# Routing inside the out-projection, and expert weights split in 2048-wide pieces, in a hybrid decoder layer on one core

## The chip, the cores and the metric

The kernel runs on one core of one Trainium2 chip. The metric is the device time of one execution in microseconds (us). Three runs of the kernel before took 1309.32, 1311.73 and 1313.95 us; the median is 1311.73 us.

## The reference, cut to what matters

One decoder layer on 1024 tokens of width 1024, everything in float32. The mixer half (a gated linear recurrence and an RG-LRU) ends in an out-projection; its result, normed and scaled, is added to x and gives x1. The second half is a mixture of experts:

```python
logits_g = h @ w_rg + b_rg                       # 4 groups, top 1
gate_g   = max(softmax(logits_g))
sel      = logits_e of the chosen group          # 8 experts, top 2
p_e      = softmax(sel)
w_tok    = top_v / sum(top_v) * gate_g
y        = (silu(x @ w1[e]) * (x @ w3[e])) @ w2[e]
out      = x1 + gt2 * rmsnorm(sum over the token's two experts of w_tok * y)
```

h is the normed, shifted and scaled x1. There are 32 experts with w1 and w3 of 1024 x 512 and w2 of 512 x 1024, so an expert holds 6.3 MB of weights. Every expert runs on one block of up to 128 of its tokens; a further block is needed only for an expert with more than 128.

## The kernel before, in words

Each engine's program is written out by hand, in the order in which it runs, with counting semaphores between engines; no scheduler moves anything.

**Out-projection and tail of the mixer.** Eight tiles of 128 tokens. `mix(i)` is 48 matmuls of 128 x 512 on TensorE (three products of high and low halves, L1379 to L1381). ScalarE then squares and takes the root (L762, L763), VectorE makes x1 (L1108 to L1112), ScalarE squares x1 (L767), VectorE makes the tile h2 of h (L1114 to L1119), POOL stores it to `h_rows` in DRAM, TensorE transposes it (L1563, eight of 128 x 128), ScalarE evacuates (L756), TensorE makes the 36 logits (L1569, eight matmuls, each two passes). TensorE's order in the loop is `h2_transposes(i)`, `mix(i + 2)`, `logits(i)`.

**Routing.** After the last logits VectorE works on all eight tiles at once (L1146 to L1200): bias, maxima, Exp on ScalarE, one-hots of group and experts, the tokens' weights, a one-hot of 32 experts for each token. TensorE adds them up into ranks (L1591 to L1593). VectorE then turns ranks and counts into a slot and a block for every token, overflow blocks among them (L1209 to L1239), and makes one-hots a_oh and b_oh (L1248 to L1250), from which TensorE builds the table of token numbers with 16 matmuls (L1596). VectorE reads it (L1260 to L1264) and sets `route_ready`.

**Experts.** POOL gathers the 128 rows of a block by the table (L539). TensorE transposes them (L1605, eight), ScalarE and VectorE make a high part x_hi and a low part x_lo (L777, L1269). Each 2 MB of weights (w1, w3 or w2) lies in one of six slots. ScalarE copies a quarter, 128 x 1024, to w_hi (L784), VectorE subtracts to get w_lo (L1127), TensorE multiplies (24 matmuls of 128 x 512 for each 2 MB). There are four w_hi and four w_lo buffers, and ScalarE may write one when TensorE has finished the piece four before. Between the two hidden products stand the four transposes of the gated hidden rows `sil` (L1621). SyncE loads a slot anew when VectorE has split all of it (it waits on `lo_ready`). The result y is evacuated half by ScalarE (L796), half by VectorE (L1282), and POOL scatters it to DRAM (L544). TensorE runs hidden(w1[b]), transposes of sil(b-1), hidden(w3[b]), transposes of x(b+1), down(w2[b-1]).

In DRAM `w1_v = w1.rearrange("e (k p) c -> e p k c", p=P)`: a partition holds rows k*128 + p, so a partition's share of 2 MB is eight runs of 2 KB (w1, w3) or four of 4 KB (w2).

One line of the routing is needed below, because its first operand is read with 32 bytes from one element to the next, while that of L1154 is read in order, both over 128 x 256 elements:

```python
L1154 dve.tensor_tensor(lge, lge, emax.to_broadcast([P, NT, NG, EPG]), ALU.subtract)
L1175 dve.tensor_tensor(picked, lge.rearrange("p t g e -> p t e g"), ohg.unsqueeze(2).to_broadcast(...), ALU.mult)
```

L1014 (`qo, qo, fo` in the mixer) reads and writes 128 x 512 elements that lie 8 bytes apart, L1278 multiplies 128 x 512 elements in order. L1411 is a projection in plain float32, 128 x 512, whose matmuls run as two passes each.

## Time and profile before

| what | value |
|---|---|
| median of three runs | 1311.73 us |
| the profiled execution | 1312.41 us |
| its span | 1310.1 us |
| TensorE busy | 1154.5 us, 88% |
| VectorE busy | 969.6 us, 74% |
| ScalarE busy | 712.5 us, 54% |
| POOL busy | 183.1 us, 14% |
| TensorE's share of the chain that ended last | 77% |
| DMA read and written | 280.57 MB and 25.20 MB |

Busy time is the union of an engine's instructions; the matmuls overlap, so that of TensorE says that it never stood still, not how fast it went. The span runs from the first to the last instruction, and about 2.3 us of the time lie around it. The clock column (PEclk) is the TensorE clock that was granted: 1.00 is 2.4 GHz, 0.50 is 1.2 GHz.

### The profile page before, as it was taken

How to read it: one execution, taken by the hardware profiler on the slowest of the kernel's cores; microseconds unless marked ns; L12 is line 12 of the kernel's file. 1: busy time of each engine (PE TensorE's matmuls, PEld its weight loads, DVE VectorE, ACT ScalarE, POOL GpSimd, SP SyncE). 2: the span in 40 equal slices, each digit the busy share in tenths (PEclk: the TensorE clock that was granted, in tenths of full speed). 3: DMA queues.
4: the chain of work that ended last, by engine and by line, in shares of the span. 5: the costliest groups of instructions: out<-in, count | busy, mean ns of one | idle time of the engine just before them, and what ended most of it. 6: DMA issues, size and time to landing. Idle time of an engine off the chain costs nothing.

```text
span 1310.1 us, 15347 instructions
## 1 busy us (share of the span) xinstructions
PE 1154.5 (88%) x5302; PEld 909.1 (69%) x5302; DVE 969.6 (74%) x1127; ACT 712.5 (54%) x823; POOL 183.1 (14%) x188
## 2 busy tenths in 40 slices
PE   4899989999988888999258999999999999999940
PEld 1477666777457876888257888888888888888830
DVE  4857766233577865544648999999999999999938
ACT  3565453121212032433217888888888888888835
POOL 0000000000123410000010222211222211222100
PEclk9899999999998998999559999999999999999975
DMA  9603221432301002222937999999999999999927
GB/s 354 223 1 129 73 89 33 161 129 75 118 1 67 1 2 113 72 90 82 344 121 269 369 376 367 368 361 362 376 373 370 365 359 374 390 371 369 345 111 290
DMA packets 118359, 289.54 MB, mean 221 GB/s; under 512 B 9024, under 2 KB 9264, under 8 KB 118192
## 3 DMA queue, kind: packets, MB, share of 16 engines
q1 hardware_dynamic: 102416, 247.04, 51.9%
q0 software_dynamic: 14720, 37.77, 8.0%
q10 hardware_dynamic: 1184, 4.21, 0.8%
q8 instruction: 25, 0.41, 0.1%
q14 instruction: 14, 0.11, 0.0%
HBM read 280.57 MB, written 25.20 MB: 233 GB/s over the span
## 4 chain that ended last, share of the span: by engine, by line
PE 77%; DVE 14%; DMA 4%; ACT 3%; issue 2%; SPq 0%; POOL 0%; DVEq 0%; POOLq 0%; ACTq 0%
PE banks L1379 20%; PE banks L1380 20%; PE banks L1381 20%; PE banks L1492 3%; PE banks L1411 3%; PE banks L1605 2%; PE banks L1358 1%; DVE buf L915 1%; DMA buf<-in_consts 1%; PE banks L1621 1%; PE banks L1569 1%; DMA buf<-in_w_ada 1%; PE banks L1461 1%; DVE buf L1347 1%; PE banks L1468 1%
## 5 line engine op out<-in xcount | busy, mean ns | idle before, releaser
L1127 DVE TENSOR_TENSOR w_lo<-buf,w_hi 128x1024 fp32r<-128x1024 f32 x384 | 461.2, 1222 | 29.6 <-ACT w_hi L784 7.2
L784 ACT ACTIVATE w_hi<-buf 128x1024 fp32r<-128x1024 f32 x384 | 406.7, 1062 | 110.0 <-PE banks L1381 98.8
L1379 PE MATMUL banks<-w_hi,x_hi 128*128 128x512 f32 x512 | 204.8, 400 | 6.0 <-DVE w_lo L1127 3.6
L1381 PE MATMUL banks<-w_hi,x_lo 128*128 128x512 f32 x512 | 201.6, 394 | 0.0
L1380 PE MATMUL banks<-w_lo,x_hi 128*128 128x512 f32 x512 | 201.5, 394 | 0.0
L1379 PEld LDWEIGHTS banks<-w_hi,x_hi 128*128 128x128 f32 x512 | 97.2, 190 | 26.7 <-issue 3.8
L1381 PEld LDWEIGHTS banks<-w_hi,x_lo 128*128 128x128 f32 x512 | 97.1, 190 | 21.5
L1380 PEld LDWEIGHTS banks<-w_lo,x_hi 128*128 128x128 f32 x512 | 97.2, 190 | 19.6
L1379 PE MATMUL banks<-w_hi,g_hi 128*128 128x512 f32 x256 | 104.7, 409 | 3.2 <-DVE g_lo L1273 3.2
L1381 PE MATMUL banks<-w_hi,g_lo 128*128 128x512 f32 x256 | 102.0, 399 | 0.0
L1380 PE MATMUL banks<-w_lo,g_hi 128*128 128x512 f32 x256 | 102.0, 398 | 0.0
L1381 PE MATMUL banks<-h_hi,ring_lo 128*128 128x512 f32 x256 | 101.6, 397 | 0.0
L557 POOL COPY buf<-buf 128x1 int32 (+1 forms) x32 | 28.9, 904 | 405.5 <-DVE buf L1282 405.5
L913 DVE TENSOR_SCALAR buf<-buf 128x256 f32<-128x256 f32 x16 | 5.7, 353 | 90.5 <-PE banks L1475 76.3
L1492 PE MATMUL banks<-buf,buf 128*128 128x128 f32 x448 | 58.9, 295 | 11.6 <-DVE buf L1041 5.9
L1492 PEld LDWEIGHTS banks<-buf,buf 128*128 128x128 f32 x448 | 57.0, 209 | 15.3 <-DVE buf L1041 6.3
L509 POOL DMA_DIRECT2D buf<-in_w_ada x16 | 14.4, 899 | 338.2 <-DVE buf L915 338.2
L1379 PEld LDWEIGHTS banks<-w_hi,g_hi 128*128 128x128 f32 x256 | 48.7, 190 | 13.8 <-DVE g_lo L1273 3.4
L1411 PE MATMUL banks<-buf,buf 128*128 128x512 f32 x128 | 56.6, 599 | 1.4 <-DVE buf L967 1.4
L1379 PE MATMUL banks<-wo_hi,s_hi 128*128 128x512 f32 x128 | 52.6, 411 | 5.7 <-DVE s_lo L1096 5.7
L915 DVE SCALAR_TENSOR_TENSOR buf<-buf 128x256 f32<-128x256 f32 x112 | 54.4, 486 | 4.0
L1379 PE MATMUL banks<-h_hi,w_yr_hi 128*128 128x512 f32 x128 | 52.5, 410 | 4.8 <-DVE ring_lo L951 4.8
(296 smaller groups left out, 2020.8 us busy)
## 6 DMA issues: line engine op xcount, KB each, us to landing
buf<-in_w SPq DMA_DIRECT2D x96, 2048.0 KB, 20.6
buf<-in_w_ada POOLq DMA_DIRECT2D x16, 1024.0 KB, 5.8
buf<-in_w_in SPq DMA_DIRECT2D x6, 2048.0 KB, 10.0
buf<-in_w_ada SPq DMA_DIRECT2D x4, 2048.0 KB, 20.8
buf<-y_rows SPq DMA_DIRECT2D x8, 1024.0 KB, 12.4
buf<-in_x_t SPq DMA_DIRECT2D x2, 2048.0 KB, 13.3
buf<-in_w_out SPq DMA_DIRECT2D x2, 2048.0 KB, 8.8
buf<-in_x SPq DMA_DIRECT2D x8, 512.0 KB, 3.3
```

The source lines that it names most:

```text
L509: pool.dma_start(ada_half, ada_v[:, :, c:c + 256]).then_inc(ld_ada, 16)
L557: pool.tensor_copy(sidx[:, q:q + 1], tbl[:, bass.ds(b, 1)]).then_inc(sidx_ready, 1)
L784: act.activation(w_hi[:, r, :], quarter(piece, r), ACT.Copy).then_inc(hi_ready, 1)
L915: ins = dve.scalar_tensor_tensor(dst, src[:, k, :], cs[:, k:k + 1], dst, ALU.mult, ALU.add)
L1127: dve.tensor_tensor(w_lo[:, r, :], quarter(piece, r), as32(w_hi[:, r, :]), ALU.subtract).then_inc(lo_ready, 1)
L1347: dve.scalar_tensor_tensor(y, y, rst[:, 2, i:i + 1], gate2, ALU.mult, ALU.mult).then_inc(fin_g, 1)
L1379: mm(out_, xh, wh, start=first_, stop=False)
L1380: mm(out_, xh, wl, start=False, stop=False)
L1381: return mm(out_, xl, wh, start=False, stop=last_)
L1411: return mm(out_, ring[n % 2][:, k, c], hT[:, k, t], start=k == 0, stop=k == KD - 1)
L1492: ins = mm(out_[:, c * P:(c + 1) * P], kbuf[:, h, c * P:(c + 1) * P], qbuf[:, h, c * P:(c + 1) * P], start=True, stop=True)
L1605: ins = nc.tensor.transpose(o_[:, k * P:(k + 1) * P], x_ring[:, q, k * P:(k + 1) * P], ident)
```

## The change

1. **Routing tile by tile.** After x1 of tile i VectorE picks the experts of tile i-2 (`pick_experts`, ten small operations with `max` and `max_index` on the raw logits) and adds up the counts (`count_up`, two); ahead of x1 of tile i it makes a_oh and b_oh of tile i-3 (`place`, five). TensorE gets `ranks` (three matmuls of 32 columns) and `table` (two of 64) for each tile between its other work.
2. **Slots by rank alone.** The table has one column for each expert; a token's slot is its rank. Overflow tables (the block number, the codes, the shifts) are made only inside the branch that runs when an expert has more than 128 tokens. The count that decides it, and the tokens' weights, are made on VectorE between the first weight splits (`count_over`, `token_weights`).
3. **Wide splits.** Pieces are 128 x 2048, two for each 2 MB. w_hi has four buffers of 2048, w_lo is written over the raw weights in the slot, and SyncE loads a slot anew only when TensorE has used it (`w_used`). ScalarE evacuates all of y. Four loads are issued at the end of the out-projection instead of two.
4. **Rows by partition.** The weights are read as `"e (p k) c -> e p k c"`: a partition holds rows 8p to 8p+7 (w2: 4p to 4p+3), one run of 16 KB in DRAM. To match, the transposes of x and of sil take every eighth or every fourth column.

```diff
-    w_hi, w_lo = halves("w_hi", 144, 4, D), halves("w_lo", 160, 4, D)
+    WIDE = 2 * D
+    w_hi = halves("w_hi", 144, 4, WIDE)
-    w1_v = w1.rearrange("e (k p) c -> e p k c", p=P)
+    w1_v = w1.rearrange("e (p k) c -> e p k c", p=P)
+    def every(row, n, k):
+        return row.rearrange("p (c n) -> p n c", n=n)[:, k, :]
...
-            sp.wait_ge(lo_ready, 4)
+            sp.wait_ge(w_used, 2)
             sp.dma_start(m_slots[0], w3_v[2]).then_inc(ld_m[0], 16)
...
+            def pick_experts(i):
+                dve.wait_ge(logit_mm, i + 1)
+                row = lg[:, i, :]
+                link(dve.tensor_tensor(row, ps[:, 6, 36 * i:36 * i + 36], PR("rbias"), ALU.add))
...
+                link(dve.max(top8[:, i, :], in_group))
+                link(dve.max_index(idx8, top8[:, i, :], in_group))
...
+            def place(i):
+                dve.wait_ge(oh_ready, i + 1)
+                if i >= 2:
+                    dve.wait_ge(tab_mm, i - 1)
...
+                dve.wait_ge(rank_mm, i + 1)
...
+            def count_over():
+                count_up(NT - 1)
+                dve.wait_ge(rank_mm, NT + 1)
...
+            for i in range(NT):
                 h2_transposes(i)
+                if i >= 2:
+                    ranks(i - 2)
                 if i + 2 < NT:
                     mix(i + 2)
-                logits(i)
+                if i == NT - 1:
+                    ranks(NT - 2)
+                if i >= 3:
+                    table(i - 3)
+                own_logits(i)
...
                 for k in range(KD):
-                    ins = nc.tensor.transpose(o_[:, k * P:(k + 1) * P], x_ring[:, q, k * P:(k + 1) * P], ident)
+                    ins = nc.tensor.transpose(o_[:, k * P:(k + 1) * P], every(x_ring[:, q, :], KD, k), ident)
...
-                    ins = nc.tensor.transpose(ps[:, 2, k * P:(k + 1) * P], sil[:, k * P:(k + 1) * P], ident)
+                    ins = nc.tensor.transpose(ps[:, 2, k * P:(k + 1) * P], every(sil, KF, k), ident)
...
             hidden(1, 0, 2, 2, 1, lo_ready, w_used)
+            pe.wait_ge(pre_ready, NT)
+            mm(ps[:, 5, 0:NE], ones, m_pre[:, NT, :], start=True, stop=True).then_inc(rank_mm, 1)
             x_transposes(1, 1, 16)
```

How the programs of two engines read at three places. First VectorE in one tile of the out-projection, before (buf_79 is x1, buf_74 is h2, buf_66 the tile of x, the rest small scratch):

```order
L1096 TENSOR_TENSOR s_lo<-buf_64,s_hi 128x512
L1108 RECIPROCAL buf_88<-buf_88 128x1
L1110 SCALAR_TENSOR_TENSOR buf_79<-banks,buf_88,buf_63 128x1024
L1112 TENSOR_TENSOR buf_79<-buf_79,buf_66 128x1024
L1114 RECIPROCAL buf_88<-buf_88 128x1
L1118 SCALAR_TENSOR_TENSOR buf_74<-buf_79,buf_88,buf_63 128x1024
```

The same place after the change; the rows from L1177 to L1182 are `place`, those from L1150 on the start of `pick_experts`:

```order
L1137 TENSOR_TENSOR s_lo<-buf_64,s_hi 128x512
L1177 TENSOR_TENSOR buf_95<-buf_95 128x2x32
L1178 TENSOR_SCALAR buf_95<-buf_95 128x2x32
L1180 TENSOR_TENSOR buf_95<-buf_95,banks 128x64
L1181 TENSOR_REDUCE buf_95<-buf_95 128x2
L1182 TENSOR_TENSOR buf_95<-buf_95 128x256
L1192 RECIPROCAL buf_95<-buf_95 128x1
L1194 SCALAR_TENSOR_TENSOR buf_79<-banks,buf_95,buf_63 128x1024
L1196 TENSOR_TENSOR buf_79<-buf_79,buf_66 128x1024
L1150 TENSOR_TENSOR buf_95<-banks,buf_95 128x36
L1151 TENSOR_REDUCE buf_95<-buf_95 128x1
L1152 SCALAR_TENSOR_TENSOR buf_95<-buf_95 128x4
```

Five operations now stand ahead of x1, and twelve between x1 and h2. Second, TensorE from the end of the last `mix` to the first transposes of gathered rows, before (buf_74 is h2, buf_80 its transpose, buf_66 the gathered rows):

```order
L1381 MATMUL banks<-wo_hi,s_lo 128x512
L1569 MATMUL banks<-buf_88,buf_80 128x36 x8
L1563 MATMUL banks<-buf_88,buf_74 128x128 x8
L1569 MATMUL banks<-buf_88,buf_80 128x36 x8
L1563 MATMUL banks<-buf_88,buf_74 128x128 x8
L1569 MATMUL banks<-buf_88,buf_80 128x36 x8
L1591 MATMUL banks<-buf_63,buf_88 128x256
L1592 MATMUL banks<-buf_63,buf_88 128x256
L1593 MATMUL banks<-buf_63,buf_88 128x32
L1596 MATMUL banks<-buf_88 128x47 x16
L1605 MATMUL banks<-buf_88,buf_66 128x128 x8
```

The same place after the change, from the last transposes of h2 on (L1635 and L1637 are `ranks`, L1651 is `table`, L1613 the last logits, L1677 the transposes of gathered rows):

```order
L1607 MATMUL banks<-buf_95,buf_74 128x128 x8
L1635 MATMUL banks<-buf_95 128x32 x2
L1637 MATMUL banks<-buf_95 128x32
L1635 MATMUL banks<-buf_95 128x32 x2
L1637 MATMUL banks<-buf_95 128x32
L1651 MATMUL banks<-buf_95 128x64 x2
L1613 MATMUL banks<-buf_95,buf_80 128x36 x8
L1651 MATMUL banks<-buf_95 128x64 x4
L1635 MATMUL banks<-buf_95 128x32 x2
L1637 MATMUL banks<-buf_95 128x32
L1651 MATMUL banks<-buf_95 128x64 x2
L1677 MATMUL banks<-buf_95,buf_66 128x128 x8
```

Eight small matmuls stand between the last transposes of h2 and the last logits, and nine behind the logits, where 19 stood. Third, VectorE at the start of the experts after the change (m_lo is the low part in the slot; L1238 is the first operation of `count_over` that reads TensorE's sum):

```order
L1214 TENSOR_SCALAR buf_95<-banks 128x64
L1221 TENSOR_TENSOR m_lo_89<-buf_49,w_hi 128x2048 x2
L1312 TENSOR_TENSOR x_lo<-banks,x_hi 128x1024
...
L1221 TENSOR_TENSOR m_lo_90<-buf_87,w_hi 128x2048
L1166 TENSOR_TENSOR buf_95<-buf_95 128x32
L1169 TENSOR_TENSOR buf_95<-buf_95 128x32
L1238 TENSOR_SCALAR buf_95<-banks 128x32
...
L1234 TENSOR_TENSOR buf_95<-buf_95 128x8
L1221 TENSOR_TENSOR m_lo_91<-buf_50,w_hi 128x2048
L1321 TENSOR_TENSOR buf_95<-buf_95,banks 128x512
L1312 TENSOR_TENSOR x_lo<-banks,x_hi 128x1024
```

The first split of w1[1] (m_lo_91) stands behind the count, which needs a matmul that TensorE issues after both hidden products of expert 0.

## Rows read from the trace of the kernel before

**Rows 1.** Busy time by stretch: busy us (instructions) of PE, PEld, DVE, ACT, POOL, clock, DMA share, GB/s.
```profile
633.00:665.30 32.30, 9.41 (x38) 8.76 (x38) 27.77 (x100) 4.34 (x5) 2.84 (x3) 0.50 0.70 260
709.30:1251.80 542.50, 542.50 (x2546) 446.90 (x2544) 520.76 (x486) 450.96 (x484) 111.38 (x116) 1.00 0.99 363
```

**Rows 2.** The chain of waits: start us, us, what.
```profile
578.36 0.90 PE banks L1563 x8
...
617.00 0.24 PE banks L1381
...
665.29 8.08 DMA buf<-h_rows,buf
...
673.50 1.96 PE banks L1605 x8
...
677.82 0.80 PE banks L1379
```

**Rows 3.** Timeline of PE in the tail: start us, us, instructions, idle before.
```profile
628.91 3.63 PE L1569 MATMUL banks<-buf,buf 128*128 128x36 f32 x16 [1.11 <-ACT buf L756]
```

**Rows 4.** Timeline of DVE: one tile of the out-projection, then routing.
```profile
571.48 1.23 DVE L1119 TENSOR_TENSOR buf<-buf,buf 128x1024 f32<-128x1024 f32 x1
...
633.72 0.42 DVE L1154 TENSOR_TENSOR buf<-buf 128x256 f32<-128x256 f32 x1
...
636.43 0.61 DVE L1175 TENSOR_TENSOR buf<-buf 128x256 f32<-128x256 f32 x1
...
638.53 0.22 DVE L1162 TENSOR_TENSOR buf<-buf,buf 128x64 f32<-128x64 f32 x1
638.79 0.22 DVE L1163 TENSOR_REDUCE buf<-buf 128x8 f32<-128x64 f32 x1
```

**Rows 5.** Gathers (L539), all 32 of them: issue to landing.
```profile
DMA to landing us min/median/max: 4.1/7.9/8.8
```

**Rows 6.** Timeline of PE after the first expert, and at the end.
```profile
696.06 0.47 PE L1379 MATMUL banks<-w_hi,x_hi 128*128 128x512 f32 x1 [3.60 <-DVE w_lo L1127]
...
1255.53 0.51 PE L1379 MATMUL banks<-w_hi,g_hi 128*128 128x512 f32 x1 [3.17 <-DVE g_lo L1273]
```

**Rows 7.** The page's costliest groups: count, busy us, mean ns, idle before.
```profile
L1127 DVE TENSOR_TENSOR w_lo<-buf,w_hi 128x1024 fp32r<-128x1024 f32 x384 | 461.2, 1222 | 29.6 <-ACT w_hi L784 7.2
L784 ACT ACTIVATE w_hi<-buf 128x1024 fp32r<-128x1024 f32 x384 | 406.7, 1062 | 110.0 <-PE banks L1381 98.8
```

**Rows 8.** DMA issues in 1100 to 1200 us: count, KB each, median us to landing.
```profile
buf<-in_w SPq DMA_DIRECT2D x17, 2048.0 KB, 23.6
```

**Rows 9.** Groups of DVE by line, shapes kept apart.
```profile
L1278 DVE TENSOR_TENSOR buf<-buf,banks 128x512 f32<-128x512 f32 x32 | 21.8, 682 | 3.2 <-PE banks L1381 3.2
...
L1014 DVE TENSOR_TENSOR buf<-buf,buf 128x512 f32<-128x512 f32 x4 | 2.7, 685 | 0.0
```

**Rows 10.** Timeline of PE: matmuls at the low clock, then the high one, transposes between.
```profile
678.84 0.63 PE L1381 MATMUL banks<-w_hi,x_lo 128*128 128x512 f32 x1
...
682.68 0.63 PE L1381 MATMUL banks<-w_hi,x_lo 128*128 128x512 f32 x1
...
744.95 1.03 PE L1605 MATMUL banks<-buf,buf 128*128 128x128 f32 x8
745.74 0.47 PE L1379 MATMUL banks<-w_hi,g_hi 128*128 128x512 f32 x1
...
758.75 0.39 PE L1379 MATMUL banks<-w_hi,x_hi 128*128 128x512 f32 x1
...
759.66 0.39 PE L1380 MATMUL banks<-w_lo,x_hi 128*128 128x512 f32 x1
...
762.84 1.03 PE L1605 MATMUL banks<-buf,buf 128*128 128x128 f32 x8
```

**Rows 11.** Weight loads of PE in the float32 projection, high clock.
```profile
374.27 0.19 PEld L1411 LDWEIGHTS banks<-buf,buf 128*128 128x128 f32 x1 [0.24 <-issue]
...
376.41 0.19 PEld L1411 LDWEIGHTS banks<-buf,buf 128*128 128x128 f32 x1 [0.24 <-issue]
```

More of the change, by code:

```diff
@@ new lines, in blocks_beyond @@
+            def blocks_beyond(count, chain):
+                chain(dve.tensor_scalar(n_f, count, 1.0, -1.0, ALU.max, ALU.add))
+                chain(dve.tensor_copy(n_i, n_f))
+                chain(dve.tensor_scalar(n_i, n_i, 7, None, ALU.logical_shift_right))
+                chain(dve.tensor_copy(n_f, n_i))
+            def count_over():
+                count_up(NT - 1)
+                dve.wait_ge(rank_mm, NT + 1)
+                blocks_beyond(ps[:, 5, 0:NE], link)
+                link(dve.tensor_reduce(den[:, 0:1], n_f, AX.X, ALU.add))
+                link(dve.tensor_copy(over[:, 15:16], den[:, 0:1]))
```

592 lines of the change are left out of this document (316 added, 276 removed).

## The prediction

> **What bounds the kernel now.** I read the busy time by stretch first [rows 1]. In the 542.5 us of the experts PE is busy all the time at 2.4 GHz, with VectorE at 521 and the DMA share at 0.99; in routing (633 to 665) PE is busy 9 of 32 us, at 1.2 GHz. The chain of waits [rows 2] gives the path between: the last matmul of the out-projection at 617.0, the gather issued at 665.3 and landed 8.1 later, transposes at 673.5, the first expert matmul at 677.8. So 60.8 us lie between two stretches in which PE sets the pace. An expert takes 762.84 - 744.95 = 17.89 us of PE [rows 10], and its 12 transposes are in that. What shortens routing is won once; what lengthens an expert on PE is paid 32 times.
>
> **Part 1, what the out-projection gets.** Up to its last mix PE gets ranks(0) to ranks(3), 2 + 9 matmuls, and table(0) and table(1), 4: 15 in float32, two passes each. Eight single passes take 745.74 - 744.95 = 0.79 us at the high clock [rows 10], 0.1 to 0.11 each: 3.3 us, all on the path, since PE never stands there. The mix ends at 620.3 instead of 617.0; call that T. On VectorE a tile gets 17 small operations at 0.2 to 0.45: two 64 wide follow each other in 0.26 [rows 4], the 256-wide one takes 0.42. Place comes to about 1.3 (0.95 of it behind the rank), pick and count to 2.7. max and max_index are not in the trace; the nearest rows are the small ones at 0.22, and I take 0.25; at the 0.61 of L1175 they add 0.7 for each pick, two or three of them on the path, so 0 to 2. h2 of a tile was complete at 571.48 + 1.23 = 572.7 [rows 4], and PE transposed it at 578.4 [rows 2], 5.7 us later. Place waits for ranks that PE issues 3.8 after the mix, so I count x1 2.3 later than now and h2 about 3.5 later: hidden, with 2 us to spare and the 1 us that PE itself adds. If that cover were gone, each microsecond short would be paid in up to six tiles.
>
> **Part 2, the tail, counted from T.** PE makes table(2) and logits(5) by 2.2, transposes by 3.1, ranks(4) by 3.8. VectorE's place(4) stands ahead of x1(7) and waits for it: done 4.9. x1(7) 5.1 to 7.7; pick(5) and count_up(5) to 10.4, longer than the root that ScalarE takes meanwhile; h2(7) done 13.2. At 1.2 GHz a pass is 3.63 / 16 = 0.23 us [rows 3], a matmul 0.45. Transposes 2.0 [rows 2], ranks(5), ranks(6) and table(4) 3.6, the last logits 3.6: 22.5. pick(7) 24.9, ranks(7) 26.4, place(7) 27.5, table(7) 28.5, the table read and POOL started 29.1. Before, the gather went out 48.3 after the mix. It is therefore issued at 649.4, 15.9 earlier. It landed after 8.1; all gathers range from 4.1 to 8.8 [rows 5], the short ones with no weight load beside them. Here five loads have landed and the sixth is ending: I take 6, so 2.1 more, bounds -0.7 and +4. The 4.3 from landing to the first expert matmul stay. PE starts experts at 659.8: **18.0 us won**, bounds 14 to 21.
>
> **Part 3, start and end of the experts.** VectorE's count_over waits for a matmul that PE issues behind both hidden products of expert 0. Queued behind it are the tokens' weights, the split of w1[1], the gating product and x_lo(1), and PE waits for all but the weights' result. From that matmul: 0.5 of handing over, 1.3 + 1.05 for eleven small operations, 2.3 for the wide split, 0.7, 1.2: 7.0 us. Before, PE stood 3.6 us behind its transposes (1.0) [rows 6]. Loss 2.5. At the end PE stood 3.17 for g_lo [rows 6] because ScalarE still had quarters to copy; with all pieces split ahead this is 1.1 less, and the one evacuation of y costs 0.25 more: gain 0.9. Together -1.6.
>
> **Part 4, the steady experts apart from the transposes.** VectorE: the 1024-wide subtraction takes 1222 ns, the 512-wide 682, so 1.055 ns an element and about 0.14 fixed [rows 7, 9]; 2048 wide is 2.3. Six of them, x_lo 1.15, g_lo and gating 0.6 each: 16.1 of 17.9 us, where 17.5 were. ScalarE: 1062 ns for 1024 [rows 7], 1.95 for 2048; six and about 3 more make 14.7. A piece is split while PE works on the three before it, 8.3 us, against 4.3 for both halves of the split: more slack than the 4.2 against 2.3 of now, and the idle 98.8 us of ScalarE [rows 7] show who waits for whom now. So no gain on PE, which was full, and no stall. SyncE loads a slot about 4 us later than now. From a slot's release PE reaches its next content ten pieces on, 29.8 us, less 4.3 for the splits: 25.5. Loads take 23.6 by the end [rows 8]. If transfers stay as slow the backlog just fits (cost 0 to 5 us); with runs of 16 KB instead of 2 or 4 KB I expect no worse. Taken: 0.
>
> **Part 5, the strided transposes.** Each transpose now reads x with 32 bytes, and sil with 16 bytes, from one column to the next. The trace has no such read on PE, so bounds come from what it has. On VectorE 8 bytes apart cost nothing: 685 against 682 ns for 128 x 512 [rows 9]. 32 bytes apart cost: 0.61 against 0.42 us for 256 elements [rows 4]; with 0.15 fixed that is 1.8 ns an element, where an element in order takes 1.05. PE shows the same number from another side. At 1.2 GHz nine pitches of 512-column matmuls take 682.68 - 678.84 = 3.84 us, 0.427 each, which is 512 columns at 1.2 GHz exactly. At 2.4 GHz four take 0.91, 0.2275 each, where 512 columns are 0.213 [rows 10]. This is no fixed cost of a matmul: the float32 projection, which takes two cycles a column, has (376.41 - 374.27) / 5 = 0.428 at the high clock [rows 11], 0.427 by columns. So something lets PE read 128 times four float32, 16 bytes, no faster than one in 0.2275 / 128 = 1.78 ns, the price of one strided element on VectorE. If each strided column costs PE 1.78 ns, a transpose takes 0.228 us instead of the 0.109 of now (0.85 ns a column). Per expert 7 of the 8 and 3 of the 4 are exposed (the first load hides behind the matmul ahead): 10 x 0.119 = 1.2 us. For 31 warm groups of x and 32 of sil: 31 x 0.84 + 32 x 0.36 = **37.6 us lost**. Bounds: 0 (PE's reading of a column every 0.85 ns is slow enough to hide it) and 12 x 32 x 0.119 = 46.
>
> The Trainium skill (Advanced Engine Details and Errata, SBUF Cachelines) says that reads at full speed need at least two hits on a line of 16 bytes, and that a different line for each access is penalized. By this the 37.6 would stand, and without it the sum would be the first rival's. The trace agrees on VectorE: 8 bytes apart free, 32 bytes apart 1.8 ns.
>
> **Sum**, from the profiled 1312.4: - 18.0 + 1.6 + 37.6 = 1333.6 us. That execution is 0.7 above the median of the runs, so 1333 is forecast: slower by 1.6%. Its own range is 1326 to 1342.
>
> **Rivals.**
> 1. *PE reads strided columns for free.* For it: PE takes a column of a transpose only every 0.85 ns, half its matmul rate, and a float32 pass at that pace shows no limit [rows 11]. Against: 0.85 is still under 1.78, and those columns lay in order. Then 1312.4 - 16.4 = 1296, own range 1291 to 1302. This ends on the other side, and it decides: above 0.4 us an expert (0.04 a transpose) the change loses, below it wins.
> 2. *Routing wins little.* If the small operations between x1 and h2, or place waiting for ranks, hold up PE in the out-projection (3 us in each of six tiles), the gain of 16.4 is gone: 1314 with free transposes, 1351 with dear ones. Against: h2 has 5.7 us of slack [rows 2, 4] and I count 3.5 of new work in it.
> 3. *The later release of slots starves ScalarE.* The landing time grew to 23.6 while PE never stood. With free transposes and unchanged transfers it adds up to 5 us: 1301. With dear ones an expert takes 19.1 us and the load is eased.
>
> **How the numbers follow.** Dear transposes 0.58 (a part of it, 0.02, with other losses), free ones with the gain 0.35, among them rival 3 with 0.05, rival 2 or a partial price near the balance 0.07. Faster by over 0.3% 0.36, within 0.3% (what a measurement can tell from none, 4 us) 0.04, slower 0.60. Both signs hold much, so the range covers both: 1294 to 1340.
>
> **What would show it.** The group of eight transposes (L1677) to the next matmul: 0.79 us if free, about 1.65 if dear; the distance of two of them 17.9 or 19.1. The first expert matmul at about 660, the gather issued near 649, the last mix matmul at 620.3. VectorE waiting some 8 us in L1238, PE some 6 ahead of the second expert. Waits of ScalarE for weights near zero. Wrong it would be if steady experts hold 17.9 us, or if PE stands in the out-projection.

## The result, and the profile after

| | before | after |
|---|---|---|
| median | 1312.70 us (4 runs, 1309.32 to 1313.95) | 1293.91 us (4 runs, 1293.33 to 1297.93) |
| span of the profiled execution | 1310.1 us | 1291.8 us |
| VectorE busy, ScalarE busy | 970, 713 us | 933, 686 us |
| POOL busy | 183 us | 257 us |
| DMA packets | 118359 | 48728 |
| a weight load lands after (median) | 20.6 us | 10.5 us |

The change is 1.4% faster: the ratio is 0.986, 95% interval 0.984 to 0.988. In a later series it was 0.986 again (0.983 to 0.988). The forecast was 1333, slower, with its own range of 1326 to 1342. It was wrong by 39 us; what came is the first rival, 1296 with a range of 1291 to 1302. The wide range of 1294 to 1340, laid over both signs, ends 0.1 us above the measured median.

The group of eight transposes that the forecast hung on is in this timeline of TensorE after the change, around experts 3 and 4 (start, us, line, how many):

```profile
729.13 1.04 PE L1677 MATMUL banks<-buf,buf 128*128 128x128 f32 x8
729.92 0.47 PE L1423 MATMUL banks<-w_hi,g_hi 128*128 128x512 f32 x1
...
741.03 0.63 PE L1694 MATMUL banks<-buf 128*128 128x128 f32 x4
741.42 0.48 PE L1423 MATMUL banks<-w_hi,x_hi 128*128 128x512 f32 x1
```

From the first transpose of x to the next matmul are 729.92 - 729.13 = 0.79 us, exactly what the columns in order took [rows 10]. The four transposes of sil take 741.42 - 741.03 = 0.39 us, where 0.36 were. Groups of x stand at 711.27 and 1193.49, 27 experts apart: 17.86 us an expert, where 17.90 were (709.15 and 1228.24, 29 apart). Nothing of the 37.6 us is there.

TensorE from the last mix to the second expert, where the gain lies (in brackets how long it had stood, and for whom):

```profile
546.47 1.87 PE L1613 MATMUL banks<-buf,buf 128*128 128x36 f32 x16
...
617.45 0.55 PE L1651 MATMUL banks<-buf 128*128 128x64 f32 x4
...
627.17 3.63 PE L1613 MATMUL banks<-buf,buf 128*128 128x36 f32 x16 [5.44 <-DVE buf L1160]
...
644.15 1.12 PE L1651 MATMUL banks<-buf 128*128 128x64 f32 x4 [1.03 <-DVE buf L1182]
655.95 1.94 PE L1677 MATMUL banks<-buf,buf 128*128 128x128 f32 x8 [10.68 <-DMA buf<-h_rows,buf]
660.26 0.80 PE L1423 MATMUL banks<-w_hi,x_hi 128*128 128x512 f32 x1 [2.37 <-DVE x_lo L1312]
...
672.99 0.30 PE L1715 MATMUL banks<-buf 128*128 128x32 f32 x2
673.13 1.12 PE L1677 MATMUL banks<-buf,buf 128*128 128x128 f32 x8
679.63 0.79 PE L1423 MATMUL banks<-w_hi,x_hi 128*128 128x512 f32 x1 [5.39 <-DVE x_lo L1312]
```

Cut at the same marks, the two executions compare so. The marks are logits(0), the first work of TensorE behind the last mix, the issue of the first gather on POOL, the first matmul of experts 0 and 1, and the first matmul of the last product.

| stretch | before | after | difference | predicted |
|---|---|---|---|---|
| start to logits(0) | 549.42 | 546.47 | -2.95 | 0 |
| to the end of the last mix | 67.65 | 70.98 | +3.3 | +3.3 |
| to the issue of the gather | 48.22 | 29.01 | -19.2 | -19.2 |
| to the first expert | 12.53 | 13.80 | +1.3 | -2.1 |
| to the second expert | 18.24 | 19.37 | +1.1 | +2.5 |
| to the last product | 559.47 | 557.73 | -1.7 | +36.7 |
| to the end | 54.6 | 54.4 | -0.1 | 0 |

In the first stretch the change adds no work, and I take its 2.95 us for chance: over the twelve traces of whole kernels in this study logits(0) starts anywhere from 545.28 to 550.74 us, the kernel before at 549.42 and, with strided reads, 550.74. The four traces that start below 547 us, all of kernels with the change, have a granted clock of 1.00 between 200 and 300 us; the other eight, six of them with the change, have 0.96 to 0.98 there. Behind logits(0) the marks of two executions of one kernel agree within 0.1 us up to the gather's issue. So I compare stretches, not ends. One thing stays open by this: from logits(0) to the end the two traces of the changed kernel are 15.3 and 16.4 us shorter than that of the kernel before, while the medians differ by 18.8 and 18.1. The 2 to 3 us between them lie in the start or outside the span, and two traces of the old routing are too few to say that all of it is chance.

The 19.2 us to the gather are the two parts of the routing change together, tile by tile and slots by rank alone; no run separates them.

VectorE and POOL at three places that come up below:

```profile
641.75 1.58 DVE L1178 TENSOR_SCALAR buf<-buf 128x64 f32<-128x64 f32 x1
643.16 0.22 DVE L1180 TENSOR_TENSOR buf<-buf,banks 128x64 f32<-128x64 f32 x1
...
673.33 0.19 DVE L1238 TENSOR_SCALAR buf<-banks 128x32 f32<-128x32 f32 x1 [8.21 <-PE banks L1715]
...
641.49 1.80 POOL L567 MEMSET buf<- 128x2048 f32 x1 [10.20 <-DMA h_rows<-buf]
646.46 2.22 POOL L573 DMA_INDIRECT buf<-h_rows,buf  x1 [3.17 <-DVE buf L1214]
```

### The profile page after: what moved, and what is told of

Same layout as the page of the kernel before. It is cut to its first block, busy times and chain, and to the rows that moved or that the text cites. A ratio compares the mean times of both kernels' runs of the same rounds, so it can differ in the third digit from the quotient of the medians.

```text
span 1291.8 us, 14397 instructions
## 1 busy us (share of the span) xinstructions
PE 1152.3 (89%) x5344; PEld 915.0 (71%) x5344; DVE 933.2 (72%) x966; ACT 685.5 (53%) x631; POOL 256.5 (20%) x185
## 2 busy tenths in 40 slices
DMA packets 48728, 289.55 MB, mean 224 GB/s; under 512 B 9025, under 2 KB 9265, under 8 KB 36273
## 4 chain that ended last, share of the span: by engine, by line
PE 80%; DVE 12%; DMA 3%; ACT 2%; issue 2%; SPq 0%; POOL 0%; POOLq 0%; DVEq 0%; ACTq 0%
PE banks L1423 21%; PE banks L1424 21%; PE banks L1425 21%; PE banks L1455 3%; PE banks L1536 3%; PE banks L1677 2%; PE banks L1613 1%; DMA buf<-in_consts 1%; PE banks L1402 1%; PE banks L1694 1%; PE banks L1505 1%; DVE buf L956 1%; DVE buf L1391 1%; DMA buf<-h_rows,buf 1%; DVE buf L968 1%
## 5 line engine op out<-in xcount | busy, mean ns | idle before, releaser
L1221 DVE TENSOR_TENSOR m_lo<-buf,w_hi 128x2048 fp32r<-128x2048 f32 x192 | 433.7, 2286 | 53.2 <-ACT w_hi L818 53.2
L818 ACT ACTIVATE w_hi<-buf 128x2048 fp32r<-128x2048 f32 x192 | 359.4, 1913 | 6.8 <-PE banks L1425 6.8
L1424 PE MATMUL banks<-m_lo,x_hi 128*128 128x512 f32 x512 | 201.1, 393 | 0.0
L1425 PEld LDWEIGHTS banks<-w_hi,x_lo 128*128 128x128 f32 x512 | 97.1, 190 | 20.6
L1424 PEld LDWEIGHTS banks<-m_lo,x_hi 128*128 128x128 f32 x512 | 97.3, 190 | 19.4
L1424 PE MATMUL banks<-m_lo,g_hi 128*128 128x512 f32 x256 | 101.5, 397 | 0.0
L578 POOL DMA_INDIRECT y_rows<-buf x32 | 92.8, 2898 | 28.2 <-POOL buf L589 28.2
L812 ACT ACTIVATE x_hi<-banks 128x1024 fp32r<-128x1024 f32 x32 | 32.9, 1028 | 71.2 <-PE banks L1677 71.2
L1536 PE MATMUL banks<-buf,buf 128*128 128x128 f32 x448 | 57.6, 289 | 13.8 <-DVE buf L1082 6.5
## 6 DMA issues: line engine op xcount, KB each, us to landing
buf<-in_w SPq DMA_DIRECT2D x96, 2048.0 KB, 10.5
```

The source lines that it names most:

```text
L578: pool.indirect_dma_start(y_rows, bass.IndirectOffsetOnAxis(ap=idx, axis=0), y_sb, None, bounds_check=2 * T - 1, oob_is_err=False).then_in ...
L812: act.activation(x_hi[:, q, :], ps[:, 6:8, :].rearrange("p a b -> p (a b)"), ACT.Copy).then_inc(xt_ready, 1)
L818: act.activation(w_hi[:, buf, :], m_raw[s][:, r, :], ACT.Copy).then_inc(hi_ready, 1)
L1221: dve.tensor_tensor(m_lo[s][:, r, :], m_raw[s][:, r, :], as32(w_hi[:, buf, :]), ALU.subtract).then_inc(lo_ready, 1)
L1424: mm(out_, xh, wl, start=False, stop=False)
L1425: return mm(out_, xl, wh, start=False, stop=last_)
```

## The experiments

**1. The disputed reads in the kernel before** (before_strided). The layout and the twelve strided transposes, nothing else:

```diff
-    w1_v = w1.rearrange("e (k p) c -> e p k c", p=P)      # w3, w2 too
+    w1_v = w1.rearrange("e (p k) c -> e p k c", p=P)
-        nc.tensor.transpose(o_[...], x_ring[:, q, k * P:(k + 1) * P], ident)
+        nc.tensor.transpose(o_[...], every(x_ring[:, q, :], KD, k), ident)   # and every(sil, KF, k)
```

> The kernel before with the change's weight layout and its strided transposes alone (the narrow splits, the old routing, the old order of loads). The prediction's step: 31 x 0.84 + 32 x 0.36 = 37.6 us more, 1350. Theory A and B: the twelve transposes of an expert cost 0 to 0.03 us more, so 1311 to 1315, the same time; the distance of two experts stays 17.9 us. Packets fall from 118359 to about 48700 and a weight load, 20.6 us to land at the median in the kernel before, lands sooner if its short runs cost transfer time, and as late if only the queue ahead of it does.

Measured: 1311.60 us, ratio to the kernel before 0.998 (0.995 to 1.000). The transposes of two experts lie 17.93 us apart (711.23 and 1231.11, 29 experts), 0.03 more than before, some 0.9 us in all. Packets fell to 48727, and the layout alone moved the landing times: 10.7 us for a weight load instead of 20.6, 15.0 for a gather instead of 7.9. So the price of part 5 is refuted in the very kernel whose rows it was taken from. But the reads do leave a mark. A matmul or transpose is two instructions in these traces: LDWEIGHTS, the weight load, reads one operand, and MATMUL reads the other, called the moving operand here. TensorE's weight loads of the transposes of x, by line, in the kernel before and here (duration in ns: shortest, median, longest):

```profile
L1605 PEld LDWEIGHTS banks<-buf,buf x256: 138/140/231, 673.5 to 1228.9; 128*128 128x128 f32 x128
```

```profile
L1609 PEld LDWEIGHTS banks<-buf,buf x256: 184/188/226, 675.5 to 1231.8; 128*128 128x128 f32 x128
```

A strided load is written with 188 ns instead of 140, that of sil (16 bytes apart) with 204 instead of 141. The strided operand of a transpose is its weight load, and that grew longer without a change of pace.

**2. The reads by themselves** (reads_alone).

```diff
+                for u in range(24):
+                    nc.tensor.transpose(ps[:, 4, 0:P], every(src, 4, u % 4, P), ident)
+                for _ in range(12):
+                    mm(ps[:, 0, :], r_w, r_src[:, 0:512], start=True, stop=True)
```

> The disputed reads by themselves: the kernel leaves out the whole layer and writes zeros; it runs groups of the same TensorE instruction whose operand is read with a stride of 1, 2, 4, 8 (16, 32) float32, between groups of float32r matmuls that keep the engine busy. In the change's trace a weight load of a transpose takes 188 ns (stride 8) and 204 ns (stride 4) where the kernel before has 140, yet eight transposes still end in 0.79 us. Theory A (hidden by slack): a strided weight load is really longer, by about 50 to 60 ns, and a float32 transpose hides it because its moving operand takes two cycles a column, 0.107 us against 0.053 for a load at one; then transposes keep 0.107 to 0.115 us at every stride, while matmuls with only 32 moving columns, or float32r ones with 128 moving columns at one cycle each, show the stride in their pitch: 0.06 in order, 0.10 to 0.12 with a stride. Theory B (no cost): all these pitches stay the same at every stride, and only the length written for a load changes. Theory C (the prediction's price, 1.78 ns for each column more than 8 bytes apart): the pitch of transposes goes to 0.228 us from stride 4 on, and a float32r matmul of 512 strided moving columns to 0.9 us from 0.2275. VectorE, 512 elements: 0.68 us at strides 1 and 2, 1.0 to 1.1 from stride 4 on (1.8 ns an element) if 0.61 against 0.42 us for 256 was the stride; ScalarE has no row yet, the same rule would give it 0.9 instead of 0.6.

Measured first where the clock was at 2.4 GHz. Groups whose moving operand is strided, on TensorE: 16 matmuls in float32r of 512 columns (L291 in order, L295 8 bytes apart, L299 16), then 32 passes in float32 of 128 columns (L327 in order, L331 8 bytes apart, L339 32). A group's pitch is its distance to the next row over its count.

```profile
131.20 3.79 PE L291 MATMUL banks<-r_src,r_w 128*128 128x512 f32 x16
134.83 2.88 PE L293 MATMUL banks<-r_src,r_w 128*128 128x512 f32 x12
137.55 7.41 PE L295 MATMUL banks<-r_src,r_w 128*128 128x512 f32 x16
144.78 2.92 PE L297 MATMUL banks<-r_src,r_w 128*128 128x512 f32 x12
147.54 7.52 PE L299 MATMUL banks<-r_src,r_w 128*128 128x512 f32 x16
154.88 2.94 PE L301 MATMUL banks<-r_src,r_w 128*128 128x512 f32 x12
...
209.40 3.73 PE L327 MATMUL banks<-src,ident 128*128 128x128 f32 x32
212.89 2.98 PE L329 MATMUL banks<-r_src,r_w 128*128 128x512 f32 x12
215.71 3.79 PE L331 MATMUL banks<-src,ident 128*128 128x128 f32 x32
219.25 3.01 PE L333 MATMUL banks<-r_src,r_w 128*128 128x512 f32 x12
...
232.09 7.62 PE L339 MATMUL banks<-src,ident 128*128 128x128 f32 x32
239.34 3.13 PE L341 MATMUL banks<-r_src,r_w 128*128 128x512 f32 x12
```

A moving operand pays: 0.227 us becomes 0.452 and 0.459 in float32r, so 0.44 ns a column become 0.90; in float32 0.109 becomes 0.227 at 32 bytes, 1.77 ns a column, while 8 bytes cost nothing (0.111). VectorE, 512 elements: 0.692 us in order and 8 bytes apart, 1.075 at 16 bytes, 1.165 at 32. ScalarE: 0.630, 0.670, 1.142, 1.192. All 24 transposes of a group keep their pace: 0.106 us in order, 0.117 at 16 bytes, 0.108 at 32. So strides have a price on three engines, but not where the forecast put it, and in float32r half of theory C's (0.459 us for 512 columns, where C said 0.9). B fails too, and A in part: it had the transposes right, but said 0.06 us in order and 0.10 to 0.12 strided for matmuls with 32 moving columns, and these took 0.103 and 0.213 to 0.218 at the high clock (in reads_split, next). In the groups of strided weight loads the granted clock fell (0.62 in one, 0.81 in another), so they were measured again.

**3. Load against transpose, at one clock** (reads_split). The same, with short groups between 24 matmuls, which held the granted clock at 1.00 throughout.

```diff
+    nc.tensor.transpose(ps[:, 4, 0:32], every(src[0:32], 4, u % 4, P), ident[0:32, 0:32])   # 32 moving columns
+    mm(ps[:, 5, 0:P], every(src, 4, u % 4, P), ident, start=True, stop=True)     # the transpose's operands
+    mm(ps[:, 6, :], every(r_src, 4, u % 4, P), r_src[:, 0:512], start=True, stop=True)
```

> Again the layer is left out and zeros are written; short groups of one TensorE instruction between 24 float32r matmuls each. reads_alone showed transposes (the strided operand is the weight load) at 0.106 us in order, 0.117 at stride 4, 0.108 at stride 8, but float32r matmuls with the same strided weight load at 0.2275 and 0.233, and moving operands at twice their pitch. Theory A2: a strided read takes 0.89 ns instead of 0.42; a transpose loads each of its 128 columns once (0.114 us strided, just behind the 0.107 of its moving operand), a matmul's load reads each twice (0.107 in order, 0.23 strided). Then transposes of 32 rows, whose moving operand is 32 columns, fall to about 0.055 us in order and stay at 0.108 to 0.117 strided; a float32 matmul of the same operands as the transpose takes two passes of 0.107 in order and 0.23 strided; and a float32r matmul of 512 columns, 0.2275 a pitch, just covers a strided load: 0.228 to 0.235. Theory B2: the transposes hide nothing, their load is as quick strided as in order: 32-row transposes take the same 0.055 at every stride.

TensorE's timeline: transposes of 32 rows (L247 in order, L255 16 bytes apart), of 128 rows (L267, L271), float32 matmuls of the same operands as the latter, two passes each (L279, L283), and float32r matmuls of 512 columns with the load in order and 16 and 32 bytes apart (L331, L335, L339):

```profile
30.92 1.18 PE L247 MATMUL banks<-ident,src 32*128 32x32 f32 x16
32.02 5.74 PE L249 MATMUL banks<-r_src,r_w 128*128 128x512 f32 x24
...
45.39 2.10 PE L255 MATMUL banks<-ident,src 32*128 32x32 f32 x16
47.42 5.74 PE L257 MATMUL banks<-r_src,r_w 128*128 128x512 f32 x24
...
68.07 1.91 PE L267 MATMUL banks<-ident,src 128*128 128x128 f32 x16
69.74 5.71 PE L269 MATMUL banks<-r_src,r_w 128*128 128x512 f32 x24
75.28 2.09 PE L271 MATMUL banks<-ident,src 128*128 128x128 f32 x16
77.12 5.73 PE L273 MATMUL banks<-r_src,r_w 128*128 128x512 f32 x24
...
89.94 1.95 PE L279 MATMUL banks<-ident,src 128*128 128x128 f32 x16
91.64 5.71 PE L281 MATMUL banks<-r_src,r_w 128*128 128x512 f32 x24
97.19 3.77 PE L283 MATMUL banks<-ident,src 128*128 128x128 f32 x16
100.71 5.71 PE L285 MATMUL banks<-r_src,r_w 128*128 128x512 f32 x24
...
187.83 2.43 PE L331 MATMUL banks<-r_src 128*128 128x512 f32 x10
190.09 5.61 PE L333 MATMUL banks<-r_src,r_w 128*128 128x512 f32 x24
...
203.35 2.61 PE L339 MATMUL banks<-r_src 128*128 128x512 f32 x10
205.80 5.60 PE L341 MATMUL banks<-r_src,r_w 128*128 128x512 f32 x24
```

| pitch in us | in order | 16 bytes | 32 bytes |
|---|---|---|---|
| transpose, 32 moving columns | 0.069 | 0.127 | 0.117 |
| transpose, 128 moving columns | 0.104 | 0.115 | 0.106 |
| float32 matmul pass, same operands | 0.106 | 0.220 | 0.226 |
| float32r matmul, 512 moving columns | 0.226 | 0.234 | 0.245 |

With few moving columns the stride shows in a transpose: 0.069 to 0.127. With 128 it is covered. The load of a matmul pays twice as much as that of a transpose, 0.220 to 0.226 against at most 0.127 (at most, since with 128 moving columns the pitch is lower than with 32). A2 has the order of every row right, with sizes somewhat off: 0.069 where it said 0.055, 0.127 where it said 0.117 at most, 0.245 where it said 0.235. B2 fails with the first row. That a matmul's load reads each column twice and a transpose's once fits these rows, but it is argued: no row shows the reads themselves. It also leaves something over. Already 8 bytes apart a transpose of 32 rows takes 0.127 us (L251, (39.72 - 37.69) / 16), while a matmul with 32 moving columns takes 0.109, where 0.103 is its pitch in order.

The Trainium skill (Advanced Engine Details and Errata, SBUF Cachelines) asks for two hits on a line of 16 bytes. VectorE keeps to it (8 bytes free, 16 dear). TensorE's float32r moving operand does not: its pace is halved at 8 bytes already, and there the measurement decides. The Trainium skill (TensorE: Matmul & The Clock Gate, LDWEIGHTS) gives a weight load as its columns over 1.2 in ns, which I estimate as 107 ns for 128. Matmul loads in order agree with 0.106 us; transposes of 32 rows are quicker with 0.069, and there too the measurement decides.

**4. The layout taken back** (after_in_order). The changed kernel with "(k p)" and columns in order.

```diff
-        return row.rearrange("p (c n) -> p n c", n=n)[:, k, :]
+        return row[:, k * P:(k + 1) * P]
-    w1_v = w1.rearrange("e (p k) c -> e p k c", p=P)      # w3, w2 too
+    w1_v = w1.rearrange("e (k p) c -> e p k c", p=P)
```

> The changed kernel with the weights laid out as before (runs of 2 and 4 KB) and transposes that read columns in order; wide splits, late release of the slots and the new routing stay. Theory A and B: TensorE does not care, so what differs is transfers alone. If runs of 16 KB move no faster than the short ones, the same time, 1292 to 1296. Rival (the layout carries the late release of the slots): loads are slower by the 4 us that the release is later can absorb only once, ScalarE waits for weights, 1296 to 1310. The prediction's price of strides would make this kernel 37.6 us faster, 1256.

Measured: 1296.96 us (1295.83 to 1299.74), ratio to before 0.988 (0.982 to 0.993); the medians are 2.4 to 3.1 above the changed kernel, the intervals overlap. The stretches decide: second expert to last product takes 562.72 us against 557.73 and, in a second execution of the changed kernel, 557.71. ScalarE's waits from the experts' start on (total, times, longest):

```profile
ACT w_hi L818 <- DMA buf<-in_w: 64.9, 49, 3.5
```

That row is absent in the changed kernel. Among the steady experts (700 to 1200 us) a load lands after 21.3 us here and 10.5 there. The transfers move 371 GB/s at a DMA share of 1.01 here and 380 at 0.98 there: the long runs move a little more and leave the DMA engines a little idle time. That these few per cent decide how fast a load lands is my reading; no run tests it. The 5 us are no cost of every expert: the groups of transposes lie 17.83 us apart for the first 21 distances, and then 17.87 to 19.48, so the backlog builds up first and is paid at the end. So rival 3 was real in a kernel that releases slots late and splits in wide pieces (these two were not taken apart): it starves ScalarE in 49 waits, of which TensorE feels 5 us. The layout is what took it away. The price is on the other side: gathers of 4 KB rows land after 14 us beside runs of 16 KB and after 7.8 here. They are issued early enough. The 17.83 us also show the strided reads once more: 17.86 with them, 0.03 an expert.

**5. The counts ahead of the first expert** (after_count_early).

```diff
             dve.tensor_scalar(rows, ...).then_inc(route_ready, 1)
+            count_up(NT - 1)
             ...
+            mm(ps[:, 5, 0:NE], ones, m_pre[:, NT, :], start=True, stop=True).then_inc(rank_mm, 1)
             hidden(0, 0, 0, 0, 0, lo_ready, w_used)
             hidden(1, 0, 2, 2, 1, lo_ready, w_used)
-            mm(ps[:, 5, 0:NE], ones, m_pre[:, NT, :], start=True, stop=True).then_inc(rank_mm, 1)
```

> The changed kernel with the last count_up right behind the tables, and the matmul of the counts ahead of the first hidden products instead of behind them: VectorE then does not stand 8.2 us in L1238 before it splits w1[1]. Theory (that wait ends last ahead of the second expert): x_low(1) moves from 678.4 to about 675.3, right behind ScalarE's copy of x, and the second expert starts 3 us earlier: 1291. Rival (ScalarE's copy or the late transposes of expert 1 end as late, or weights wait elsewhere): under 1 us, 1293 to 1294.

Measured: 1291.72 us, ratio 0.983 (0.977 to 0.988). The second expert follows the first after 15.82 us instead of 19.37, so 3.5 us are won there. TensorE's wait for L1312 ahead of it falls from 5.39 to 2.37:

```profile
679.15 0.50 PE L1423 MATMUL banks<-w_hi,x_hi 128*128 128x512 f32 x1 [2.37 <-DVE x_lo L1312]
```

The wait in L1238 was what ended last there. Part of it is lost ahead of the first expert, which stands 14.70 us behind the gather's issue, where the changed kernel's two traces have 13.80 and 14.13: POOL's gather instruction takes 2.62 us instead of 2.22, and the rows land later. The gain in the medians alone (1291.72 against 1293.91) is within the noise.

**6. x1 ahead of place, and the clearing of the ring** (after_tail, after_x1_first). VectorE waits for ranks(4) in place(4) while x1(7) could run. These two, the kernels of 7 and 8 and after_start are one execution each, so their distances inside a trace are read and not their times; in the two traces of the changed kernel such distances agree within 0.1 us, that from the gather to the first expert within 0.4.

```diff
-                if i >= 3:
-                    place(i - 3)
                 dve.wait_ge(ss_ready, i + 1)
                 ...                                    # x1(i)
+                if i >= 3:
+                    place(i - 3)
                 if i >= 2:
                     pick_experts(i - 2)
```

> The changed kernel with place(i-3) behind x1(i) instead of ahead of it on VectorE, and GpSimd's clearing of the ring right behind the last store of h2 instead of behind its landing. Theory: VectorE's 2.8 us of waiting for ranks(4) leaves the path of x1(7), so the first of the late logits goes from 627.2 to about 625 (9.7 us behind the last mix to 7.5), and L1178 of the last place takes 0.25 us instead of 1.58: the gather is issued 25.5 to 26 us behind the last mix, where it is 29.0 now. Rival 1 (L1178 was not held by the clearing): only 27. Rival 2 (the reordering delays x1 or h2 in the out-projection, and PE stands there): logits(0) to the last mix becomes more than the 70.3 of now.

> place(i-3) behind x1(i) alone, GpSimd's clearing of the ring left where the changed kernel has it. In after_tail the late logits came 1.9 us earlier, but the clearing then held L1154 for 1.42 us instead of L1178, and the gather came only 0.9 earlier. Theory (both can be had, since the last place waits for ranks(7) anyway): the gather is issued 27.0 to 27.2 us behind the last mix instead of 29.0. Rival (the clearing falls on another instruction that is on the path): 28.

Measured: logits(6) start 7.85 us behind the last mix in both instead of 9.72, but after_tail issues its gather after 28.12 and after_x1_first after 27.12, of 29.01. Where the clearing comes right behind the store, it holds L1154 for 1.42 us, and there ranks(6) wait for it; where it is left, it holds L1178 for 1.90, and the next instruction has to wait for ranks(7) anyway (in the mended kernel below nothing holds L1178, and the gather comes 0.27 earlier, at 26.85). In the changed kernel itself the 1.58 us of L1178 cost nothing. In its second trace (after_again) the clearing comes a little later and holds no one:

```profile
644.13 0.25 DVE L1178 TENSOR_SCALAR buf<-buf 128x64 f32<-128x64 f32 x1
...
644.68 1.80 POOL L567 MEMSET buf<- 128x2048 f32 x1 [11.01 <-DMA h_rows<-buf]
648.85 2.21 POOL L573 DMA_INDIRECT buf<-h_rows,buf  x1 [2.36 <-DVE buf L1214]
```

The gather goes out 648.85 - 619.82 = 29.03 us behind the last mix there, against 29.01 with L1178 held. So the theory of after_x1_first was right, that of after_tail only half: it had taken the longest row for the costliest. Why L1178 is held is in the Trainium skill (SBUF — State Buffer, SBUF: two separate sides), which tells of a port pair that VectorE or GpSimd locks for a whole instruction while the other waits; the trace agrees as far as L1178 ends at 643.33 with the memset at 643.29.

**7. Two loads behind the gathers** (after_loads_late).

```diff
+            sp.wait_ge(ld_g[0], 16)
+            sp.wait_ge(ld_g[1], 16)
             sp.dma_start(m_slots2[4], w2_v[0]).then_inc(ld_m[4], 16)
             sp.wait_ge(logit_mm, NT)
             sp.dma_start(m_slots[5], w1_v[2]).then_inc(ld_m[5], 16)
```

> The changed kernel with the loads of w2[0] and w1[2] behind the landing of the first two gathers, instead of 5 us ahead of their issue. Theory (the gather lands late because 4 MB of weights are in the queues ahead of it): from issue to the first transposes 4.5 to 6 us instead of 9.5, first expert 12.5 - 4 = about 9.5 us behind the issue, where 13.8 is now; the experts absorb the later loads, since the queues are 5% idle there. Rival 1: the gather is slow for another reason (VectorE splits beside GpSimd's 2.2 us of writing descriptors, where it took 1.1 before): 8 to 9.5 as now. Rival 2: ScalarE then waits for w2[0] ahead of the second expert, and what was won is lost there: second expert 23 us behind the first instead of 19.4.

Measured:

```profile
650.55 2.22 POOL L575 DMA_INDIRECT buf<-h_rows,buf  x1 [3.13 <-DVE buf L1216]
...
656.04 1.95 PE L1679 MATMUL banks<-buf,buf 128*128 128x128 f32 x8 [6.69 <-DMA buf<-h_rows,buf]
```

That is 5.5 us from the issue to the transposes instead of 9.5, the first expert 9.8 behind the issue instead of 13.8; the second 19.71 behind the first, where 19.37 were, and no wait of ScalarE for weights. So 4.0 us are won, and 3.7 of them stay. POOL's instruction took 2.22 us as before, so its length is not what the landing waits for. The time of this one execution, 1294.28 us, does not show the gain, since its logits(0) starts at 550.54, 4.1 us later than in the changed kernel's trace.

**8. TensorE kept busy** (after_kept_busy).

```diff
+                if i == NT - 2:
+                    pe.wait_ge(x1_ready, NT - 1)
+                    keep_busy(22)                      # float32 matmuls into a bank nobody reads
                 own_logits(i)
...
+            keep_busy(40)
             pe.wait_ge(route_ready, 1)
```

> The changed kernel with 22 float32 matmuls of no use ahead of logits(6), where PE stands 5.4 us, and 40 ahead of the first transposes, where it stands 10.7 us; their result is written to a bank that nobody reads. Theory (the path from the last mix to the second expert is paid at 1.2 GHz because PE stood): with the clock kept at 2.4 GHz logits(6) takes 1.8 us instead of 3.6, the same for logits(7), and transposes, ranks and tables halve: gather issued 24 to 26 us behind the last mix instead of 29.0, the nine slow matmuls of the first expert (0.43 us each) take 0.23: 1.8 us more, in sum 1286. Rival (PE's pace is not what ends last, VectorE is): 28 to 29 us, 1293; or the filler is in the way: later than now.

Measured: logits(6) at 2.4 GHz, 1.97 us instead of 3.63, but the gather comes 28.83 us behind the last mix, of 29.01. TensorE then stood 1.13 us for VectorE's h2(7), and from there to 644.0 the granted clock was 0.50 again. The theory falls, the rival holds: VectorE's x1, pick and h2 end last there. Ahead of the experts the transposes were quick, but 2.37 us of standing later the matmuls were back at 0.43 us each for nine of them.

**9. The mends together** (after_start, mended, beside after_again).

```diff
             hidden(0, 0, 0, 0, 0, lo_ready, w_used)
+            x_transposes(1, 1, 16)
             hidden(1, 0, 2, 2, 1, lo_ready, w_used)
-            x_transposes(1, 1, 16)
```

ScalarE then makes w_hi(4), silu and x_hi(1), VectorE w_low(4) and x_low(1), in this order; the rest is as in 5, 6 and 7.

> The changed kernel unaltered, once more, beside the other kernels of this group and beside the kernel before. Theory (the mixer ahead of the change starts the out-projection anywhere from 545 to 551 us in the traces, whichever kernel it is, and that is chance): its profile puts logits(0) somewhere in that range, the distances behind it are those of before within 0.1 us (70.3 to the end of the last mix, 100.0 to the issue of the gather), and the median is 1292 to 1296. Rival (the change made the mixer 3 us quicker): logits(0) at 545 to 547 again.

> The start of the experts alone out of the mended kernel (counts early, transposes of expert 1 between the hidden products of expert 0). Theory: the first expert begins 13.8 us behind the gather as in the changed kernel, the second 13.7 us behind the first instead of 19.4; early counts alone gave 15.8. Rival: ScalarE's copies of w1[1] end last, 15 to 16.

> Four mends of the changed kernel together: place(i-3) behind x1(i); the loads of w2[0] and w1[2] behind the landing of the first two gathers; the last count_up and the matmul of the counts ahead of the first expert; PE transposes expert 1 between the two hidden products of expert 0, with ScalarE and VectorE in that order too. Theory: they lie one behind the other on the path and add up: gather 1.9 us earlier, landing 4.0 earlier, and the distance of the first two experts from 19.4 to about 13.7 (48 matmuls, nine of them at 1.2 GHz, and eight transposes), 5.7 us; together 11 to 12: 1282 to 1284. Rival (VectorE and ScalarE cannot feed both experts by then, or the late loads starve ScalarE): the distance stays at 16 or more and the sum is 1286 or more.

TensorE in the mended kernel:

```profile
619.48 0.55 PE L1653 MATMUL banks<-buf 128*128 128x64 f32 x4
...
652.01 1.95 PE L1679 MATMUL banks<-buf,buf 128*128 128x128 f32 x8 [6.88 <-DMA buf<-h_rows,buf]
...
656.32 0.80 PE L1425 MATMUL banks<-w_hi,x_hi 128*128 128x512 f32 x1 [2.10 <-DVE x_lo L1314]
...
664.50 1.04 PE L1679 MATMUL banks<-buf,buf 128*128 128x128 f32 x8
665.29 0.48 PE L1425 MATMUL banks<-w_hi,x_hi 128*128 128x512 f32 x1
```

Measured: mended 1281.07 us (1278.56 to 1283.85), ratio to before 0.976 (0.973 to 0.978); the unaltered change beside it 1294.58 (1291.68 to 1297.50). The gather goes out at 646.33, 26.85 behind the last mix; the first expert stands at 656.32, 9.99 behind that; the second needs another 14.5 us (670.85), no wait before it. In after_start that distance is 14.8, but its first expert stands 15.04 behind the gather, not the 13.8 that I expected: as in after_count_early the early counts cost part of their gain there. For the distance I had said 13.7: some thirteen matmuls, not nine, ran at 1.2 GHz. The four mends add up: 2.2 to the gather, 3.8 to the first expert, 4.8 to the second by the stretches. A further 2.3 lie behind it (the last product starts at 1226.22, 555.4 us on, where 557.7 were): TensorE had not stood ahead of the second expert, so that one does not begin at 1.2 GHz, as it does at 679.63 in the changed kernel, where eleven matmuls are 0.43 us apart instead of 0.23. In sum 13.1 us, against 13.5 between the medians. after_again put logits(0) at 548.86, where the changed kernel's first trace had 546.47: one kernel, two starts, 2.4 us apart.

## Why the prediction was wrong, point by point

**Part 5 failed, and by itself it turned the sign.** The term was 12 strided transposes an expert at 0.119 us exposed each, 37.6 us. Measured alone (reads_alone) a transpose of x costs 0.108 - 0.106 = 0.002 more and one of sil 0.117 - 0.106 = 0.011: 0.06 us an expert, 2 in all; in the kernel before 0.03 an expert, 0.9 in all. The figure of 1.78 ns is right for what a strided float32 operand costs TensorE in a matmul, 1.72 to 1.77 ns a column loaded and 1.77 moved. The step that failed is taking it over to a transpose. Its strided operand is the weight load, and a transpose's load pays at most 0.127 us for 128 columns, 0.99 ns each, and the moving of the transpose before it, 0.104 us, covers nearly all of that. The second prop of the step, that 0.2275 us a matmul shows TensorE at 16 bytes in 1.78 ns, was a coincidence of numbers: 512 float32r columns that lie 16 bytes apart, a new 16 bytes each, take 0.459 us, 0.90 ns and not 1.78 for each. Why a matmul of 512 columns in order takes 0.226 us and not 0.213 stays open.

The prediction named the point from which rival 1 decides: under 0.4 us an expert, 0.04 a transpose, the change wins. By its own sum the balance lies a little higher, at 16.4 / 32 = 0.51 us an expert, 0.05 for each of the ten transposes that it counts. It came to 0.002 to 0.011 each. What it had against the rival, "0.85 is still under 1.78", compared a price of VectorE with a rate of TensorE that no row tied together.

**Part 1 held**: 3.3 us for the 15 small matmuls; TensorE did not stand in the out-projection, so rival 2 did not come. Max and max_index took 0.20 and 0.09 + 0.18, near the 0.25 taken. The last mix ended at 617.45, not 620.3, since the start was 2.95 earlier.

**Part 2 held in its larger term**: gather 29.0 behind the last mix where 29.1 was said. The landing missed: 9.5 us from the issue to the transposes where the kernel before has 8.2 [rows 2]; 2.1 was to be gained with -0.7 as the lower bound, and 1.3 was lost, outside it. The step "five loads have landed and the sixth is ending" left out that the fifth and sixth are issued at 641.45 and 641.83, five us ahead of the gather; taking those two away gives 5.5. The layout has a part in it too: the same gather takes 9.0 us from issue to transposes in before_strided, 8.2 in the kernel before.

**Part 3 held in kind.** Loss 1.1 at the second expert where 2.5 was said; VectorE stood 8.21 us in L1238, TensorE 5.4 where I had 6. At the end TensorE stood 1.92 for g_lo instead of 3.17, 1.25 gained for 0.9.

**Part 4 held**: no stall of TensorE among the steady experts, VectorE at 443 of 500 us (15.8 of 17.86 an expert, 16.1 said), ScalarE without a wait for weights. "With runs of 16 KB I expect no worse" was the right side by more than I knew: without them the backlog does not fit (64.9 us of waits, 5 us on the path). One thing was put at nothing and is small but there: with the same reads in order, an expert takes 17.83 us in after_in_order and 17.90 in the kernel before; why was not tried.

**Rival 1** had the sum, 1296 against 1293.9, and the mechanism in its coarse form: the transposes hide the stride because a moving column every 0.85 ns is slow enough. That the strided load of a transpose costs only half that of a matmul it did not have. The 2 us that it was off are no more than the start's share.

## What to carry to other kernels

Before a stride is priced, find out which operand it is and what paces the instruction: a weight load that ends under a moving operand has slack, and the load's own row grows long before the pitch does. A price carried from one engine to another by two equal numbers is a guess; where it decides the sign, give it the chance of a guess. Around a hand-over the wait to mend is the one that ends last, which the next instruction's own wait tells, not the longest row: the held L1178, 1.3 us too long, cost nothing, and two weight loads, 4 MB in all, issued 5 us ahead of a gather cost 4.

## What the runs showed of the hardware that I had not expected

- TensorE at 2.4 GHz, float32 read from SBUF 16 or 32 bytes apart: moving operand 0.84 to 0.90 ns a column instead of 0.44 in float32r, 1.72 to 1.77 instead of 0.85 in float32; weight load of a matmul 0.220 to 0.226 us for 128 columns instead of 0.106; of a transpose at most 0.127 instead of 0.069.
- At 8 bytes apart VectorE (0.692 us) and a float32 moving operand (0.111) lose nothing, a float32r moving operand loses as much as at 16 bytes (0.452 against 0.227), and the load of a transpose too (0.127 against 0.069).
- ScalarE pays as VectorE does: 1.142 us instead of 0.630 for 512 elements 16 bytes apart.
- The layout of a load halves its time to land at nearly the same throughput: with partition runs of 16 KB a weight load lands after 10.5 us and a gather of 4 KB rows after 14, at 380 GB/s and a DMA share of 0.98; with runs of 2 and 4 KB after 21 and 8, at 371 GB/s and 1.01.
- POOL's scatter instruction takes 3.10 us beside the 2048-wide splits and 1.10 beside the 1024-wide ones (medians; with the old layout 2.70 and, in before_strided, 1.10); it lies off the path. Its cause was not tried.
